# The order of the kernel products in an S5 output step: lag by lag over four row quadrants, or bank by bank

## The chip, the cores and the metric

The kernel runs on all 8 cores of one Trainium2 chip (two dies of four cores). Each core computes 8192 of the 65536 tokens by itself; the cores do not talk to each other. The metric is the device time of the slowest core, in microseconds (us).

## The reference

A decoder block on `x` of shape (32, 2048, 1024), one layer:

```
xn = rmsnorm(h); u_a, v_a, z_a, x_b, z_b, g_a, g_b = split(xn @ w_in)       # 6144 columns
y_a = gelu(u_a) * (tril(W_s) layernorm(gelu(v_a)) + b)  per chunk of 128;  y_a = (y_a * silu(z_a)) @ w_a_down
h_t = Abar h_{t-1} + Bbar x_b[t];  y_t = Re(C h_t) + D x_b[t]               # 32 groups of 16 channels, 64 complex states
y_b = gelu(y);  p, q = split(y_b @ w_glu);  y_b = (p * sigmoid(q) * silu(z_b)) @ w_b_down
h = h + (sigmoid(g_a) * y_a + sigmoid(g_b) * y_b) @ w_out;  out = rmsnorm(h)
```

The change touches the S5 part, the recurrence `h_t` and its output `y_t`. The kernel cuts a sequence into chunks of L = 4 steps. The state at a chunk's start goes through a scan. The output of a step is the sum of two parts: the inputs of the same chunk times short convolution kernels of lag 0 to 3 (`Kc`, with D in lag 0), and the state at the chunk's start times C and powers of Abar (`VV`).

## The kernel before, in words

A core works in 8 supersteps `st` of 1024 tokens, each in two halves `h` of 512 tokens. Weights come as blocks from HBM into a ring of five buffers (`ring`), read by TensorE as 128x128 tiles; `tile` (L318) is eight such matmuls of 512 columns into one PSUM bank, `tile4` (L324) is four. The order of work on each engine is written out by hand, one program for each engine, tied together by semaphores. TensorE's program for one superstep is:

1. XB, ZA and ZB tiles, with `states(0)` and `states(1)` in between (L334: the scan's inputs from `WS` and `ub`, four row quadrants next to each other, each into its own bank).
2. V products (L407) and U tiles, and spatial products (L341).
3. MID: the tiles `ga`, `ad`, `gb`. After entry 9 comes `s5_out(0)`, after entry 11 `states(2)` and after entry 21 `states(3)`. `ad` tiles are read by VectorE's L1058.
4. `glu(0)` to `glu(3)`, `s5_out(1)`, two GB tiles, `glu(4)` to `glu(7)` (L324 from `ub`).
5. END: the tiles `gb` and `bd`; then the output projection (L509).

`s5_out(h)` fills banks 4 to 7. Bank 4+s holds, in its four column quadrants of 32 partitions (T = 0 to 3), the output of half h. The partitions 32s to 32s+31 of `ub` are the input of bank 4+s. For each s it issues sixteen kernel products (L350, array tile 32x32 at row 32s and column 32T) with 512, 384, 256 and 128 columns for the lags tau = 0 to 3. Then it issues 32 output products (L356, array tile 128x32 at column 32T, 128 columns). It waits for GpSimd's `pool_h` at its start (the states in `hsh`). Its last matmul sets `pe_y`. On that ScalarE's `y_evict` waits, four activations (L705) that write the output back into `ub`. GpSimd's `unrotate` for the units 4 to 7 writes `hsh` anew once `s5_out(0)` has read it. `states(2)` and `states(3)` release the units 4 to 7 on VectorE (L972 to L986), which go on to GpSimd's `unrotate` (L1158 to L1173), which `s5_out(1)` needs. Both `states(2)` and `glu(4)` wait for `act_y`, the end of `y_evict`. GpSimd's L1238 makes `szb` from the gated outputs of `glu`.

In the first superstep the weights are loaded as float32 (`xin<-wblk`) and cast by ScalarE (L567) between its other work.

Of the kernel before, what the change touches and what calls it, by code (L numbers as in the profile page):

```python
# [20 lines left out]
L = 4  # L21
# [50 lines left out]
def build_program(nst=NST):  # L72
# [65 lines left out]
    def bank(i):  # L138
        return ps[:, 512 * i:512 * i + 512]
# [131 lines left out]
    def pe_program(pe):  # L271
# [31 lines left out]
        for st in range(nst):  # L303
# [40 lines left out]

            def s5_out(h):
                pe.wait_ge(pool_h, 8 * st + 4 * h + 4)
                for s in range(4):
                    for tau in range(L):
                        for T in range(4):
                            pe.matmul(bank(4 + s)[32 * T:32 * T + 32, NC_ * tau:512], lhsT=Kc[32 * s:32 * s + 32, T, tau, :],  # L350
                                      rhs=ub[32 * s:32 * s + 32, T, h, 0:NC_ * (L - tau)], start=(tau == 0), stop=False,
                                      tile_position=(32 * s, 32 * T), skip_group_check=True)
                    for j in range(L):
                        for ri in range(2):
                            for T in range(4):
                                ins = pe.matmul(bank(4 + s)[32 * T:32 * T + 32, NC_ * j:NC_ * j + NC_], lhsT=VV[:, 4 * T + s, j, ri, :],  # L356
                                                rhs=hsh[:, 4 * T + s, ri, :], start=False, stop=(ri == 1), tile_position=(0, 32 * T),
                                                skip_group_check=True)
                ins.then_inc(pe_y, 1)
# [68 lines left out]
            for m, (kind, ct, h, bk) in enumerate(MID):  # L428
                if m < 4:
                    pe.wait_ge(act_vn, 8 * st + 7 + m // 2)  # L430
                else:
                    pe.wait_ge(*mid_free(st, *last[bk]))
                last[bk] = (kind, ct, h, bk)
                if kind == "ad":
                    pe.wait_ge(dve_sp, 16 * st + 8 * h + 8)
                tile({"ga": GA, "ad": AD, "gb": GB}[kind], ct, h, gusz if kind == "ad" else xnT, bk).then_inc(pe_mid[kind], 1)

                for hd in {1: [0], 2: [1], 3: [2], 4: [3], 5: [4], 6: [5], 7: [6, 7]}.get(m, []):
                    if hd < 2:
                        pe.wait_ge(act_u, 16 * st + 15 + hd)  # L440
                        pe.wait_ge(act_vn, 8 * st + 8)
                    else:
                        pe.wait_ge(dve_sp, 16 * st + 5 + hd)
                    spatial(1, hd, 4 + hd % 4)
                if m == 9:
                    pe.wait_ge(dve_sp, 16 * st + 16)
                    if st == 0:
                        pe.wait_ge(dve_tab, 1)
                    s5_out(0)
                if m == 11:  # L450
                    pe.wait_ge(act_y, 8 * st + 4)
                    states(2)
                if m == 21:
                    pe.wait_ge(dve_scan, 8 * st + 6)
                    states(3)
# [12 lines left out]
            glu(2, 0, (act_gq, 8 * st + 1), (dve_gp, 8 * st + 1))  # L468
            glu(3, 2, (act_gq, 8 * st + 2), (dve_gp, 8 * st + 2))
            s5_out(1)  # L470
            pe.wait_ge(act_gq, 8 * st + 3)
            tile(GB, 3, 0, xnT, 0).then_inc(pe_mid["gb"], 1)
# [916 lines left out]
```

## Time and profile before

| | |
|---|---|
| Time, median of 3 runs | 2326.56 us (2325.15 to 2720.24) |
| Profiled execution | 2314.47 us, span 2312.9 us on the slowest core (2306.7 to 2312.9) |
| Busy: TensorE, VectorE, GpSimd, ScalarE | 93%, 57%, 40%, 37% |
| L350 (1024 kernel products), L356 (2048 output products), share of the chain | 2%, 2% |
| Mean granted TensorE clock, the two dies | 0.991, 0.989 of full speed |

Busy time is the time in which an engine had an instruction in flight. Matmuls overlap each other, so the chain of waits is the better measure of what a group of them costs: it goes from the last instruction back to what released each step, and gives each piece the time up to the next. "Issue" in it is time in which the engine waited for nothing that the profile shows.

### The profile page before, as it was taken

The page shows a single profiled execution, that of the slowest core. Times are in us where ns is not written, and L with a number is a line of the kernel's source. Part 1 is how long each engine was busy: PE and PEld are TensorE (multiplying, and loading weights), DVE is VectorE, ACT ScalarE, POOL GpSimd, SP SyncE. Part 2 cuts the span into 40 slices and gives each one's busy share as a digit, 9 for nine tenths or more (in the row PEclk, how much of TensorE's full clock was granted, in tenths as well). Part 3 has the DMA queues.
Part 4 walks back from the last instruction along what each step waited for, and adds up shares of the span by engine and source line. Part 5 has one row for each costly group of instructions (what it writes and reads, how often), then busy time and mean ns, then how long its engine had stood idle before and what let it go on. Part 6 is the DMA issues. An engine that isn't in the chain of part 4 may idle for free.

```text
span 2312.9 us, 44077 instructions; the slowest of 8 cores (2306.7 to 2312.9 us)
## 1 busy us (share of the span) xinstructions
PE 2162.4 (93%) x14948; PEld 1011.1 (44%) x14948; DVE 1309.0 (57%) x2126; ACT 853.9 (37%) x1250; POOL 933.2 (40%) x979
## 2 busy tenths in 40 slices
PE   0589979999999999999999999999999999999997
PEld 0244434444444444445444444444444444444443
DVE  4856717547375664736475473656647455664743
ACT  2456533542235312453235422354124532244223
POOL 4551423623345151741537133451517406272244
PEclk9999989999999999999999999999999999999999
DMA  6874885723364233724246143652338241451412
GB/s 211 253 228 134 263 216 166 233 67 111 118 215 132 83 111 115 260 73 129 96 151 228 49 134 102 191 174 83 105 116 261 77 126 59 171 169 43 138 56 100
DMA packets 91048, 332.18 MB, mean 144 GB/s; under 512 B 10448, under 2 KB 10448, under 8 KB 90832
## 3 DMA queue, kind: packets, MB, share of 16 engines
q1 hardware_dynamic: 61776, 224.46, 30.6%
q10 hardware_dynamic: 28800, 104.87, 14.6%
q8 instruction: 128, 2.10, 0.4%
q14 instruction: 88, 0.72, 0.1%
q0 software_dynamic: 256, 0.03, 0.1%
HBM read 276.86 MB, written 52.46 MB: 142 GB/s over the span
## 4 chain that ended last, share of the span: by engine, by line
PE 82%; DVE 7%; DMA 3%; issue 2%; ACT 2%; POOL 1%; ACTq 1%; another core or an unknown queue 0%; DVEq 0%; POOLq 0%; SPq 0%
PE ps L318 49%; PE ps L324 9%; PE ps L407 9%; PE ps L509 9%; DVE s5b L986 2%; PE ps L350 2%; PE ps L356 2%; DMA xin<-wblk 2%; PE ps L334 1%; PE ps L341 1%; DVE ps L974 1%; DVE s5b L972 1%; ACTq L605 1%; DVE xnT L952 1%; DVE vn L1058 1%
## 5 line engine op out<-in xcount | busy, mean ns | idle before, releaser
L318 PE MATMUL ps<-xnT,ring 128*128 128x512 bf16 x5120 | 1157.6, 380 | 74.0 <-DVE xnT L952 63.6
L318 PEld LDWEIGHTS ps<-xnT,ring 128*128 128x128 bf16 x5120 | 495.2, 98 | 659.0 <-issue 84.5
L627 ACT ACTIVATE gate<-ps 128x512 bf16<-128x512 f32 x384 | 226.8, 597 | 635.1 <-PE ps L318 619.7
L1158 POOL TENSOR_TENSOR s5b<-s5b,EC 128x1024 f32<-128x1024 f32 x64 | 150.7, 2354 | 422.9 <-DVE s5b L986 420.6
L318 PE MATMUL ps<-gusz,ring 128*128 128x512 bf16 x1024 | 234.1, 382 | 21.1 <-DVE vn L1058 21.0
L407 PE MATMUL ps<-wvo,xnT 128*128 128x512 bf16 x1024 | 231.7, 379 | 0.1
L509 PE MATMUL ps<-wvo,vn 128*128 128x512 bf16 x1024 | 222.3, 379 | 0.0
L1032 DVE BATCH_NORM_STATS2 bn<-ps 128x6 f32<-128x512 f32 x64 | 44.7, 699 | 283.0 <-ACT ps L670 282.8
L986 DVE TENSOR_TENSOR_SCAN s5b<-RHO,carry,ps 128x128 f32<-128x128 f32 x512 | 197.1, 458 | 11.4 <-DVE ps L977 11.4
L1224 POOL TENSOR_SCALAR mv<-mv 128x1 f32<-128x1 f32 x64 | 16.4, 257 | 359.1 <-DVE mv L1035 359.0
L318 PEld LDWEIGHTS ps<-gusz,ring 128*128 128x128 bf16 x1024 | 98.0, 98 | 144.0 <-issue 32.5
L1058 DVE SCALAR_TENSOR_TENSOR vn<-gate,ps 128x512 bf16<-128x512 bf16 x128 | 84.3, 679 | 132.6 <-PE ps L318 132.6
L1116 POOL TENSOR_SCALAR stat<-stat 128x1 f32<-128x1 f32 x64 | 36.2, 565 | 294.6 <-ACT junk L594 291.4
L1238 POOL TENSOR_TENSOR szb<-tq,szb 128x512 bf16<-128x512 bf16 x64 | 73.6, 1153 | 200.5 <-DVE tq L1070 200.5
L1160 POOL TENSOR_TENSOR s5b<-s5b,ES 128x1024 f32<-128x1024 f32 x64 | 150.4, 2351 | 9.2
L509 PEld LDWEIGHTS ps<-wvo,vn 128*128 128x128 bf16 x1024 | 100.2, 98 | 120.8
L1143 POOL TENSOR_TENSOR xin<-xin,fg_bc 128x1024 f32<-128x1024 f32 x64 | 150.5, 2357 | 1.5 <-ACT xin L599 0.4
L1070 DVE SCALAR_TENSOR_TENSOR tq<-gq,ps 128x512 bf16<-128x512 bf16 x64 | 43.9, 688 | 187.4 <-ACT gq L627 187.4
L407 PEld LDWEIGHTS ps<-wvo,xnT 128*128 128x128 bf16 x1024 | 99.0, 98 | 115.6 <-issue 1.0
L594 ACT ACTIVATE junk<-xin 128x1024 bf16<-128x1024 f32 x64 | 67.6, 1057 | 188.1 <-DVE xin L1007 185.3
L1088 DVE SCALAR_TENSOR_TENSOR tq<-gate,ps 128x512 bf16<-128x512 bf16 x128 | 87.4, 683 | 81.8 <-PE ps L324 67.5
L324 PE MATMUL ps<-ub,ring 128*128 128x512 bf16 x512 | 117.6, 389 | 12.0 <-ACT gate L627 9.6
(133 smaller groups left out, 2381.0 us busy)
## 6 DMA issues: line engine op xcount, KB each, us to landing
ring<-wsc SPq DMA_DIRECT2D x196, 512.0 KB, 4.1
xin<-x ACTq DMA_DIRECT2D x120, 512.0 KB, 5.5
xin<-wblk SPq DMA_DIRECT2D x72, 512.0 KB, 8.0
y<-xin SPq DMA_DIRECT2D x64, 512.0 KB, 4.7
s5b<-xT ACTq DMA_DIRECT2D x60, 512.0 KB, 5.3
wvo<-wsc SPq DMA_DIRECT2D x56, 512.0 KB, 7.2
wsc<-ring SPq DMA_DIRECT2D x28, 512.0 KB, 8.8
rs_bc<-rsd ACTq DMA_DIRECT2D x8, 512.0 KB, 12.7
```

The lines of the kernel that those rows point to most:

```text
L318: ins = pe.matmul(bank(bk), lhsT=w[:, 256 * k + o:256 * k + o + 128], rhs=rhs[:, k, 512 * h:512 * h + 512], start=(k == 0), stop=(k == 7))
L324: ins = pe.matmul(bank(bk), lhsT=w[:, 512 * k + o:512 * k + o + 128], rhs=rhs[:, k, 512 * h:512 * h + 512], start=(k == 0), stop=(k == 3))
L407: ins = pe.matmul(bank(pb + hf), lhsT=xnT[:, k, 128 * i:128 * i + 128], rhs=wvo[:, k // 2, o:o + 512], start=(k == 0), stop=(k == 7))
L509: ins = pe.matmul(bank(pb + hf), lhsT=yag[:, k, 128 * C:128 * C + 128], rhs=wvo[:, k // 2, o:o + 512], start=(k == 0), stop=(k == 7))
L627: act.activation(out=out, in_=bank(bk), func=func, scale=scale).then_inc(kind_act, 1)
L986: ins = dve.tensor_tensor_scan(out=b[:, s, ri, :], data0=RHO[:, q:q + 1].to_broadcast([128, NC_]), data1=a[:, s, ri, :], initial=carry[:, ...
L1058: dve.scalar_tensor_tensor(out=yag[:, ct, 512 * h:512 * h + 512], in0=gate[:, 2 * (ct % 4) + h, :], scalar=1.0, in1=bank(bk), op0=ALU.add, ...
L1088: dve.scalar_tensor_tensor(out=t, in0=gate[:, 2 * (ct % 4) + h, :], scalar=1.0, in1=bank(bk), op0=ALU.add, op1=ALU.mult).then_inc(dve_bd1, 1)
L1143: pool.tensor_tensor(out=x[:], in0=x[:], in1=fg_bc[:], op=ALU.mult).then_inc(pool_of, 1)
L1158: pool.tensor_tensor(out=a, in0=b, in1=ecb, op=ALU.mult).then_inc(pool_u1, 1)
L1160: pool.tensor_tensor(out=b, in0=b, in1=esb, op=ALU.mult).then_inc(pool_u2, 1)
L1238: pool.tensor_tensor(out=z, in0=tq[:, g % 2, :], in1=z, op=ALU.mult).then_inc(pool_gm, 1)
```

## The change

The loop over the banks s was the outer loop around both kinds of product. Now the kernel products stand in a nest of their own: lag, column quadrant, and innermost the bank with its row quadrant. All 64 of them come first. The loop over s with the 128 output products follows. The same matmuls write the same places. `start` (the first write of an accumulation) stays on lag 0 of every bank and column quadrant.

```
             def s5_out(h):
                 pe.wait_ge(pool_h, 8 * st + 4 * h + 4)
-                for s in range(4):
-                    for tau in range(L):
-                        for T in range(4):
+                for tau in range(L):
+                    for T in range(4):
+                        for s in range(4):
                             pe.matmul(bank(4 + s)[32 * T:32 * T + 32, NC_ * tau:512], lhsT=Kc[32 * s:32 * s + 32, T, tau, :],
                                       rhs=ub[32 * s:32 * s + 32, T, h, 0:NC_ * (L - tau)], start=(tau == 0), stop=False,
                                       tile_position=(32 * s, 32 * T), skip_group_check=True)
+                for s in range(4):
                     for j in range(L):
                         for ri in range(2):
                             for T in range(4):
```

## Rows read from the trace of the kernel before

**Rows 1.** The page, busy time of each engine, share, instructions.

```profile
PE 2162.4 (93%) x14948; PEld 1011.1 (44%) x14948; DVE 1309.0 (57%) x2126; ACT 853.9 (37%) x1250; POOL 933.2 (40%) x979
```

**Rows 2.** The page, chain that ended last, by engine and by line.

```profile
PE 82%; DVE 7%; DMA 3%; issue 2%; ACT 2%; POOL 1%; ACTq 1%; another core or an unknown queue 0%; DVEq 0%; POOLq 0%; SPq 0%
PE ps L318 49%; PE ps L324 9%; PE ps L407 9%; PE ps L509 9%; DVE s5b L986 2%; PE ps L350 2%; PE ps L356 2%; DMA xin<-wblk 2%; PE ps L334 1%; PE ps L341 1%; DVE ps L974 1%; DVE s5b L972 1%; ACTq L605 1%; DVE xnT L952 1%; DVE vn L1058 1%
```

**Rows 3.** Waits of TensorE, whole span: us in total, times, longest.

```profile
PE ps L318 <- DVE xnT L952: 63.6, 1, 63.6
PE ps L318 <- DVE vn L1058: 21.0, 16, 1.7
...
PE ps L324 <- ACT gate L627: 9.6, 1, 9.6
```

**Rows 4.** Chain of waits, 1072 to 1088 us: start, us, what.

```profile
1072.08 1.73 PE ps L318 x8
...
1077.71 0.65 PE ps L350 x16
1078.36 0.56 PE ps L356 x32
...
1082.00 0.56 PE ps L356 x32
1082.56 3.60 PE ps L318 x16
1086.16 1.00 PE ps L334 x64
```

**Rows 5.** Timeline of TensorE, 1077.60 to 1077.66: start, us, line, shapes, count.

```profile
1077.64 0.40 PE L350 MATMUL ps<-ub,Kc 32*32 32x512 bf16 x4
```

**Rows 6.** Groups by form, L350: busy us, mean ns, idle before.

```profile
L350 PE MATMUL ps<-ub,Kc 32*32 32x512 bf16 x256 | 25.5, 388 | 0.0
...
L350 PE MATMUL ps<-ub,Kc 32*32 32x128 bf16 x256 | 15.1, 218 | 0.0
```

**Rows 7.** Chain of waits in the first superstep, both calls.

```profile
244.61 0.48 PE ps L350 x5
245.08 2.30 issue
...
299.36 19.79 DMA xin<-wblk
...
331.62 0.21 issue
```

**Rows 8.** Chain of waits, first call of the seventh superstep.

```profile
1889.23 0.65 PE ps L350 x16
...
1892.13 0.47 issue
...
1896.43 4.71 PE ps L318 x14
```

**Rows 9.** The page, the queue of TensorE's instructions: packets, MB, share.

```profile
q8 instruction: 128, 2.10, 0.4%
```

**Rows 10.** Stretch of one call: busy of engines, then clock, DMA share, GB/s.

```profile
1077.70:1082.56 4.86, 4.86 (x194) 3.08 (x194) 0.88 (x2) 0.00 (x0) 0.00 (x0) 1.00 0.02 3
```

**Rows 11.** Timeline of ScalarE, 1082 to 1085: first and last of four.

```profile
1082.67 0.60 ACT L705 ACTIVATE ub<-ps 128x512 bf16<-128x512 f32 x1 [8.17 <-PE ps L356]
...
1084.11 0.62 ACT L705 ACTIVATE ub<-ps 128x512 bf16<-128x512 f32 x1
```

**Rows 12.** Timeline of GpSimd, 1129 to 1146.

```profile
1129.05 0.21 POOL L1173 TENSOR_TENSOR carry<-s5b 128x4 f32<-128x4 f32 x1
...
1144.83 1.15 POOL L1238 TENSOR_TENSOR szb<-tq,szb 128x512 bf16<-128x512 bf16 x1 [0.58 <-DVE tq L1070]
```

**Rows 13.** Stretch at the lower clock in the seventh superstep (columns as in rows 10).

```profile
1892.80:1899.60 6.80, 6.80 (x98) 3.30 (x91) 0.00 (x0) 2.07 (x4) 0.00 (x0) 0.50 0.09 12
```

More of the change, by code:

```diff
@@ L346, in s5_out @@
                 pe.wait_ge(pool_h, 8 * st + 4 * h + 4)
-                for s in range(4):
-                    for tau in range(L):
-                        for T in range(4):
+                for tau in range(L):
+                    for T in range(4):
+                        for s in range(4):
                             pe.matmul(bank(4 + s)[32 * T:32 * T + 32, NC_ * tau:512], lhsT=Kc[32 * s:32 * s + 32, T, tau, :],
@@ L352, in s5_out @@
                                       tile_position=(32 * s, 32 * T), skip_group_check=True)
+                for s in range(4):
                     for j in range(L):
```

## The prediction

> **What bounds the kernel now.** I read the page's busy shares first [rows 1]: TensorE is busy 2162.4 of 2312.9 us. Then the chain of waits [rows 2]: 82% of the span is TensorE's own work, and the two lines that the change reorders, L350 and L356, have 2% each. Then TensorE's waits over the whole span [rows 3]. Apart from the first one (63.6 us, the start), they are short. Sixteen waits of 1.3 us for VectorE's L1058 are the largest group. No wait is for a DMA. So TensorE works back to back in all supersteps but the first, and time taken out of it there shortens the run, as long as the engines behind it keep up.
>
> One call of `s5_out` in the chain [rows 4] is four times the same pair: L350 x16 in 0.65 us, L356 x32 in 0.56 us, 4.84 us in all. There are 16 calls (8 supersteps, 2 halves).
>
> **What the reordering does to one call.** The instructions are the same 64 kernel products (L350) and 128 output products (L356), each with its weight load. Only the order changes; no wait, DMA or other engine's program is touched.
>
> *Where the 0.65 us go.* Eight full products of 512 columns take 1.73 us [rows 4], so 128 columns stream in 54 ns. The sixteen kernel products of a bank are four lags with 512, 384, 256 and 128 columns. If the four column quadrants of a lag stream together, the lags need (4+3+2+1) x 54 = 540 ns, and 0.11 us of the 0.65 is left. The timeline says that they do go together: four products of 385 ns are over after 0.40 us [rows 5], so their starts are about 5 ns apart. The mean durations by form fall from 388 to 218 ns between 512 and 128 columns, 57 ns for each 128, about the same stream rate [rows 6]. The 32 output products are eight groups of four, 8 x 54 = 432 ns, and 0.13 us of the 0.56 is left. I read the two remainders as the price of changing the shape of the array, from 32x32 to 128x32 and back.
>
> *After.* For each lag and column quadrant the four row quadrants stand next to each other, so sixteen products of one lag use sixteen different quarters of rows and columns, and write four banks.
> - Kernel products, if all sixteen stream together: 540 ns of columns once, in place of four times; 0.11 us of shape change once; and the sixteen starts at about 4 ns each delay the last by some 0.04 us more than four starts do. That is 0.69 us in place of 4 x 0.65 = 2.60. Saved: 1.91 us.
> - Output products: 4 x 432 ns and one 0.13 us, in place of four. Saved: 0.39 us; the first remainder already includes the exit to the next tile, so I count three of 0.12: 0.35 us.
> - Sum: 2.26 us a call, 4.84 to 2.58; times 16 is 36.1 us.
>
> *The unknown is whether sixteen go together.* The trace has both halves of it. Column quadrants overlap (above). Row quadrants overlap in `states` at L334: 64 products in 1.00 us [rows 4], which is sixteen groups of four at 54 ns and 0.13 us of shape change. Four rows by four columns is nowhere in this trace. The bounds: at best 0.69 us, at worst each column quadrant waits for the one before, and the kernel products still need 4 x 540 ns. I take the best, because both rows nearest to it show full overlap. Even the 128-column lag, in which sixteen starts must fit into 54 ns, has room by the spacing of [rows 5] (16 x 4 = 64 ns, 0.01 us over).
>
> **What it loses: the supply of instructions.** In the first call the chain has 2.30 us of "issue" in the middle of L350 [rows 7], in the second 0.21 us in L356 [rows 7], and in the first call of the seventh superstep 0.47 us in L350 [rows 8]. TensorE waits there for nothing that the profile shows. The instruction queue moved 128 packets in 2.10 MB [rows 9], while TensorE ran 2 x 14948 loads and products: some 234 of them for each packet. A call issues 384, so it holds 1.6 packets. I take the stalls to be late packets. If a packet lands at its own time, what is saved ahead of the stall is lost again in a longer stall:
> - The stalls at about the 101st product of 192 (first call, seventh superstep): 2.64 us of the call lie ahead of it now, about 1.2 us after. 1.45 us lost, twice.
> - The stall near the 171st: 2.1 us lost.
> Together 5.0 us. Then, in the other 13 calls, a packet's worth of 117 pairs is used in 1.6 us in place of 2.95. Nothing in the trace tells how fast a packet comes when it is asked for; it did in 2.95 us without a stall in most calls. The bounds are 0 and 13 x 0.6 x 1.35 = 10.5 us. I take 1.5 us, near the lower end, since the packets themselves are on the move for a small part of the time (0.4% of 16 engines) and DMA is nearly idle around the calls (share 0.02) [rows 10].
>
> The Trainium skill, "Runtime: NRT & Kernel Launch", Instruction fetch mechanics, says that instructions come in blocks of 16 KiB (256 instructions), fetched while the current ones run, and that crossing a block is mostly hidden. The trace agrees on the size (2.10 MB in 128 packets is 16.4 KB each), and shows three crossings that were not hidden. By the rule alone nothing would be lost: 36.1 us, 2290.5; by the rows 6.5 us less.
>
> **What stands behind the calls.** ScalarE's four `y_evict` activations wait for the end of the call, as the first of them does for 8.17 us [rows 11]. They take 2.06 us (1082.67 to 1084.73), beside two tiles of 3.5 us on TensorE, before `states(2)` or `glu(4)` needs them. They start earlier with the call's end, so the cover of 1.4 us stays. The units on VectorE and the unrotations on GpSimd start after `states(2)`, thus after the first call, and move with it; GpSimd's last write for the second call is over at 1129.26, 13.4 us before TensorE gets there at 1142.7 [rows 12]. `szb` from GpSimd is ready at 1145.98 [rows 12], and its first reader stands behind the second call (it ends at 1147.9), two tiles of GB and four of `glu`: 2.3 us less between them does no harm. The 1.3 us waits at L1058 [rows 3] follow from `states(3)` and stay. In the first superstep a wait of 9.6 us for ScalarE (`gate`) follows the first call [rows 3]; the chain there goes from TensorE's tiles over ScalarE's casts and 19.79 us of weight DMA [rows 7]. If DMA alone paces it, the first call's gain of 0.8 us that is left is lost too; that is inside the range.
>
> **Sum.** 36.1 - 5.0 - 1.5 = 29.6, so 30 us. The profiled execution took 2314.47 us with a span of 2312.9, and would take 2284.5. The median of the three runs shown is 2326.56, 12.1 us more than the profiled one; I move it by the same 30 us: 2296.5. That is 1.3%. The verdict's bound of 2% (about what a measurement of this kernel can tell from no change) is 46.5 us, and all of L350 is only 41.6 us (16 x 2.60).
>
> **Rivals.**
> - *The sixteen don't go together* (12%). Products of one column quadrant in four rows overlap as in `states`, but the next column quadrant waits for them. The kernel products keep 4 x 540 ns, and only three double shape changes go: 3 x 0.24 = 0.72 us a call, 11.5 us, 2315. For it: no row shows a 4x4 group. Against it: rows and columns each overlap fully alone.
> - *Starts are spaced wider* (6%). If products start at least 25 ns apart, 64 of them need 1.6 us plus 0.11. The call then saves 0.9 + 0.35 us, the whole 20 us: 2307. Against it, 64 products of L334 in 1.00 us are at most 14 ns apart, and by [rows 5] about 5. The Trainium skill, "TensorE: Matmul & The Clock Gate", Part 1, states such a floor of about 25 ns from start to start, however small the product. The trace disagrees with it: by [rows 5] the step is a fifth of that.
> - *Instruction supply takes more* (12%). 36.1 - 5.0 - 10.5 = 20.6 us is left, and 2306; with other packets that now come late too, 2310. For it: three stalls are there already, and the call uses instructions nearly twice as fast.
> - *TensorE's clock falls, and the run gets slower* (5%). In the seventh superstep the clock was at its lower level (granted 0.50, 1.2 GHz in place of 2.4) from 1892.8 to 1899.6, right after the 0.47 us stall inside the call [rows 8, 13]. The price: the call took 7.20 us in place of 4.84, 0.47 of them stall, so 1.89; the next 14 tile products took 4.71 in place of 3.02, so 1.69; 3.6 us together. If longer stalls after the change drop the clock in the calls, each fall costs more than the 2.26 us gained. From ten falls of the 16 calls on (36.1/3.6) it is slower; with all 16, 57.6 - 36.1 = 21.5 us slower, 2348. Against it: `states` runs such short products at full clock, and the clock row of the page shows only nines.
> - *More than 2% faster* (3%): it would need a gain beyond the whole of L350, by something that the trace doesn't show.
> That the order on the engine isn't changed at all I leave out: TensorE runs L350 and L356 in the order of the program [rows 4].
>
> **How the numbers follow.** My forecast, 2289 to 2304, has 62%. Supply (2306 to 2310), spacing (2307) and no overlap (2315) add 30%. Range 2286 to 2317: the best call with no supply loss at all gives 2290.5, and a few us are for the move between executions. Outside lie the clock and the gain past 2%. Faster by over 2%: 0.04; slower by over 2%: 0.02, since even the clock rival stays at 0.9%; within 2%: 0.94.
>
> **What will show it.** In the chain of a middle superstep, L350 x64 in one piece of about 0.7 us, and L356 x128 in about 1.9 us; 2.6 us a call. L350 at 2.2 us would be the first rival, at 1.7 the second. "Issue" pieces inside L356 would be the third, and granted clock 0.5 around 240, 327, 537 and so on the fourth. The waits of TensorE other than these should be the same to 3 us. I am wrong if the time behind the calls grows: a wait at L324 for `ub`, or at L318 for `gate`, that takes up what the call gave.

## The result: 2306.03 us, two thirds of one per cent less

| | before | changed |
|---|---|---|
| Median of 21 runs, us | 2325.15 (2314.97 to 2720.24) | 2306.03 (2298.17 to 2681.46) |
| Ratio to before, 95% interval | | 0.9934 [0.9914, 0.9954] |
| Profiled execution, us | 2314.47, span 2312.9 | 2312.74, span 2311.1 |
| Spans of the cores, us | 2306.7 to 2312.9 | 2290.1 to 2311.1 |

The ratio is a gain of 15.3 us (0.0066 x 2325). I had forecast 30. The highest times in brackets are of executions in which a whole die of the chip ran at a lower clock; every ratio and time given below leaves those out.

The two profiled spans differ by 1.8 us only, and that misleads. The list of the cores says why. It gives the span and mean granted clock of each core of the changed kernel:

```profile
core 1: 2311.1 us, clock 0.965
...
core 5: 2293.9 us, clock 0.990
...
core 7: 2290.1 us, clock 0.991
```

The slowest core is one of a pair (0 and 1) that had a clock of 0.81 in part of the first superstep. The section on the hardware comes back to it. To see what the change did I compare core 7 with core 7: a mean clock of 0.991 in both kernels, 2306.7 us before and 2290.1 us after.

The page of the changed kernel, for its slowest core: busy time by engine, then the chain that ended last.

```profile
PE 2149.8 (93%) x14948; PEld 1005.6 (44%) x14948; DVE 1307.0 (57%) x2126; ACT 854.2 (37%) x1250; POOL 930.8 (40%) x979
...
PE 81%; DVE 7%; DMA 3%; issue 3%; ACT 2%; POOL 1%; ACTq 1%; another core or an unknown queue 1%; DVEq 0%; POOLq 0%; SPq 0%
```

The instructions are the same in number [rows 1]. TensorE's share of the chain went from 82 to 81%, and "issue" from 2 to 3% [rows 2]. Part of TensorE's work has turned into waiting for nothing that the profile shows.

A call that nothing disturbs, in the chain of waits of core 7 (start us, us, what):

```profile
1338.94 3.45 PE ps L318 x16
1342.39 0.85 PE ps L350 x60
1343.25 1.90 PE ps L357 x128
1345.15 3.56 PE ps L318 x16
```

The call is now 0.85 + 1.90 = 2.75 us in the chain, where it was 4.84 [rows 4]. So 2.1 us are saved, as the new order should. And a call in the third superstep, from the same core and view:

```profile
807.75 0.85 PE ps L350 x60
808.60 1.68 PE ps L357 x112
810.27 1.17 issue
811.44 0.41 PE ps L357 x16
```

After 112 output products TensorE stands still for 1.17 us, and more than half of the gain is gone. TensorE's waits over the whole span of core 7 (us in total, times, longest) show how often:

```profile
PE ps L318 <- DVE vn L1059: 20.9, 16, 1.7
PE ps L357 <- issue: 16.1, 11, 3.9
```

In the kernel before, core 7 had in this view only two of this kind inside the calls:

```profile
PE ps L350 <- issue: 3.3, 2, 3.1
```

The sixteen waits for VectorE [rows 3] are what they were, 21.1 us before on this core and 20.9 after.

**The account of core 7.** I take each call from the start of the last tile product before it to the start of the first one behind it, counted from TensorE's instruction records. A clean call took 5.16 us and takes 3.06. Over 16 calls that would be 33.6 us. The sixteen calls together went from 87.9 to 67.7 us, 20.2 less. The difference to 33.6 is waits inside the calls, 4.5 us before and 18.5 after (0.6 us is left, in smaller gaps). Core 7 gained more than most: core 5 went from 89.0 to 68.6, and the mean of the eight cores from 89.1 to 70.8, 18.4 less. The span fell by 16.6 us and not by 20.2, since core 7 came to its first call 4.4 us later than in the profile before (239.0 and 243.4), ahead of anything that the change touches. The eight cores reach it at 237 to 248 us in the profile before, and at 240 to 247 in this one.

The question of the experiments is therefore: what are these waits, and would the order give 33 us without them?

### The profile page after: what moved, and what is told of

Read it like the earlier page. It is cut to its first block, busy times and chain, and to the rows that moved or that the text cites. A ratio compares the mean times of both kernels' runs of the same rounds, so it can differ in the third digit from the quotient of the medians.

```text
span 2311.1 us, 44077 instructions; the slowest of 8 cores (2290.1 to 2311.1 us)
## 1 busy us (share of the span) xinstructions
PE 2149.8 (93%) x14948; PEld 1005.6 (44%) x14948; DVE 1307.0 (57%) x2126; ACT 854.2 (37%) x1250; POOL 930.8 (40%) x979
## 4 chain that ended last, share of the span: by engine, by line
PE 81%; DVE 7%; DMA 3%; issue 3%; ACT 2%; POOL 1%; ACTq 1%; another core or an unknown queue 1%; DVEq 0%; POOLq 0%; SPq 0%
PE ps L318 49%; PE ps L324 10%; PE ps L510 9%; PE ps L408 8%; DVE s5b L987 2%; PE ps L357 1%; DMA xin<-wblk 1%; PE ps L334 1%; PE ps L341 1%; DVE ps L975 1%; DVE s5b L973 1%; DVE xnT L953 1%; ACTq L606 1%; DVE vn L1059 1%; DMA rsd<-rs 1%
## 5 line engine op out<-in xcount | busy, mean ns | idle before, releaser
L318 PE MATMUL ps<-gusz,ring 128*128 128x512 bf16 x1024 | 236.7, 385 | 18.4 <-DVE vn L1059 18.3
L510 PE MATMUL ps<-wvo,vn 128*128 128x512 bf16 x1024 | 227.9, 386 | 0.0
L1225 POOL TENSOR_SCALAR mv<-mv 128x1 f32<-128x1 f32 x64 | 16.4, 256 | 359.5 <-DVE mv L1036 353.4
L1059 DVE SCALAR_TENSOR_TENSOR vn<-gate,ps 128x512 bf16<-128x512 bf16 x128 | 84.4, 679 | 125.2 <-PE ps L318 125.1
```

Of the source, the lines that this page charges most:

```text
L318: ins = pe.matmul(bank(bk), lhsT=w[:, 256 * k + o:256 * k + o + 128], rhs=rhs[:, k, 512 * h:512 * h + 512], start=(k == 0), stop=(k == 7))
L510: ins = pe.matmul(bank(pb + hf), lhsT=yag[:, k, 128 * C:128 * C + 128], rhs=wvo[:, k // 2, o:o + 512], start=(k == 0), stop=(k == 7))
L1059: dve.scalar_tensor_tensor(out=yag[:, ct, 512 * h:512 * h + 512], in0=gate[:, 2 * (ct % 4) + h, :], scalar=1.0, in1=bank(bk), op0=ALU.add, ...
```

## Where the waits fall: the thought behind the experiments

The instruction records of core 7 give for each wait the product at which TensorE stood (1 to 64 kernel products, 65 to 192 output products of the call). Calls are numbered superstep.half:

| call | 1.1 | 1.2 | 2.1 | 2.2 | 3.1 | 4.1 | 6.2 | 7.1 | 7.2 | 8.1 | 8.2 |
|---|---|---|---|---|---|---|---|---|---|---|---|
| product | 149 | 171 | 163 | 184 | 176 | 190 | 110 | 102 | 124 | 116 | 137 |
| us | 4.16 | 3.16 | 1.21 | 1.61 | 1.38 | 1.44 | 0.56 | 1.84 | 0.74 | 1.99 | 0.37 |

The other cores wait at the same products, up to 1.7 us more or less. In call 7.1 only cores 1, 2 and 7 wait, and the short waits at 124 and 137 are missing on one and on two cores. A 12th place, 97 in call 5.2, has 0.1 to 0.9 us. From superstep to superstep the place moves by 13 or 14 products.

TensorE has 32763 instructions in this trace (loads, products, waits and a handful at the start), and they came in 128 packets of 16.4 KB, as before [rows 9]: 256 in each. A superstep has 4069 of them. That is 27 short of 16 x 256, so each packet border falls 27 instructions, or 13.5 products, later in the next superstep. Counted from the first instruction in the trace, all eleven waits of the table stand 186 or 187 instructions behind a multiple of 256. So one place in each packet fits them all. I call it the border; whether it is the packet's very edge or up to 70 instructions away from it the count does not tell.

A call has 384 instructions, so one or two borders fall into it. A border between product 97 and 198 brought a wait, but for call 7.1 on five cores; one at 90 or earlier brought none. The later it lies, the more of the 256 instructions ahead of it are short products: three quarters at 97, all from 128 on. 256 instructions of the old call took 4.84 x 128/192 = 3.2 us, which was just late now and then (0.52 us in the seventh superstep). In the new call they take 1.8.

The trace has the packets themselves too. From the start of call 7.1 on core 7 to the end of its wait (1874.0 to 1877.1 us) DMA moved a single packet, and it was one of instructions:

```profile
DMA packets 1, 0.02 MB, mean 5 GB/s; under 512 B 0, under 2 KB 0, under 8 KB 0
...
q8 instruction: 1, 0.02, 1.9%
```

By its record it ran from 1874.71 to 1875.64, and TensorE went on at 1877.09, 1.45 us later. The same holds elsewhere. The traces of this case, all runs and all cores, have 566 waits of over 0.5 us inside calls, and 565 of them end 1.1 to 1.7 us after an instruction packet has ended (median 1.4), though such a packet comes only once in 18 us. The five cores that do not wait in call 7.1 had the same packet moved 5.3 to 6.3 us ahead of the call; on the three that wait it started 0.8 to 0.9 us behind the call's start. A packet takes 0.9 us or more to move, and with the 1.4 us behind it TensorE went on, in the first calls of supersteps 2 to 8, 3.1 us after the call's start at the earliest. Why a packet is moved ahead of the call in one case and only within it in another the traces do not show.

The last place is even behind the call. In the chain of core 7, call 3.2:

```profile
873.21 1.90 PE ps L357 x128
875.11 1.19 PE ps L318 x5
876.29 0.95 issue
```

This theory (late instruction packets, placed by the count of instructions) stood against these: the waits belong to the new order's products themselves (banks or array tiles in conflict, other engines' traffic at these times), or the missing gain is the clock's.

## Experiments

All edits are against the changed kernel, but for the ninth. "Sum of calls" is that of core 7, counted as above (before 87.9, changed 67.7).

**1. Kernel products first, but bank by bank.**

```
-                for tau in range(L):
-                    for T in range(4):
-                        for s in range(4):
+                for s in range(4):
+                    for tau in range(L):
+                        for T in range(4):
```

> All 64 kernel products ahead of the 128 output products, but still bank by bank (s outermost): only the changes of array shape go, the sixteen of a lag don't meet. Theory (instructions come late): kernel products in one piece of 4 x 0.54 + 0.11 = 2.3 us, an undisturbed call 0.7 us shorter than before; waits of the kind called issue inside the output products, in the same calls and at the same product numbers as after the change (97th to 190th), but shorter, 0 to 0.8 us, since the first 64 products take 1.5 us longer; their sum 3 to 5 us over the run. Time 11.5 - 4 = 7 us less than before, ratio about 0.997. Rival (the waits come from packing sixteen products of one lag): no issue waits beyond those of before, 11 us less, ratio 0.995.

Measured: 0.9948 [0.992, 0.9976], the number that the rival gave, but not its sign, a call without new waits: the waits came at the same products (149, 171, 163, 184, 176, 190, 97, 116). They were smaller than with the change, 11.8 us, and more than the 3 to 5 expected. The sum of calls is 70.7. The chain of core 7:

```profile
1339.06 1.44 PE ps L350 x53
1340.50 1.90 PE ps L357 x128
```

A clean call takes 3.65 us, 0.59 more than with the lags outermost, and not the 1.4 more that four banks one after the other would cost: the kernel products' starts span 1.29 us, where 4 x 0.54 is 2.2. Why, the records of L350 in the first 0.4 us of this call show (duration ns min/median/max, first and last start, forms):

```profile
L350 PE MATMUL ps<-ub,Kc x20: 267/321/385, 1339.0 to 1339.4; 32*32 32x512 bf16 x8, 32*32 32x384 bf16 x8, 32*32 32x256 bf16 x4
```

In the program the first twenty products are four each of 512, 384, 256 and 128 columns of bank 0, then four of 512 of bank 1. What had started is eight of 512, eight of 384, four of 256 and none of 128. The second bank's row quadrant does not wait until the first one's lags are through. So the mechanism of the change is smaller than I had put it: most of the 2.10 us comes from putting the kernel products in one piece (1.51, fewer shape changes and the overlap of neighbouring banks together), and 0.59 from going lag by lag. The call's gain was twice the 0.7 us expected, which is why the ratio lies below the 0.997 expected in spite of the longer waits.

**2. The bank before the column quadrant inside a lag.**

```
                 for tau in range(L):
-                    for T in range(4):
-                        for s in range(4):
+                    for s in range(4):
+                        for T in range(4):
```

> As after the change, but inside a lag the column quadrants are innermost and the row quadrants outside them. Theory (sixteen different tiles of the array stream together, in whatever order they are issued): the same 0.70 us from the first to the last kernel product, the same waits, ratio 0.993 as for the change. Rival (the row quadrants have to be neighbours): kernel products back at 2.2 us, call 1.5 us longer than after the change, ratio 0.996 to 0.998.

Measured: 0.9935 [0.9903, 0.9966], kernel products in 0.70 us, nine waits inside the calls and every one at one of the change's places, 16.8 us in all, sum of calls 66.8. That the row quadrants stand "next to each other" is worth nothing by itself; the lag as the outer loop is.

**3. The same program, 64 instructions later.**

```
+        for _ in range(64):
+            pe.wait_ge(dve_ones, 1)
```

(64 waits that are always fulfilled, in the set-up of TensorE's program; lines move by two.)

> The changed kernel with 64 more waits for a semaphore that has long been set, at the very start of TensorE's program, in time in which it idles anyway. Nothing else is changed: all later instructions stand 64 places further on. Theory (blocks of 256 instructions arrive late when two block borders are met within one call): every border is met 32 products earlier in its call. The issue waits move from products 149, 171 (first superstep), 163, 184, 176, 190, 102, 124, 116, 137 to 117, 139, 131, 152, 144, 158, those of the second calls of supersteps 6 and 7 and the first calls of supersteps 7 and 8 nearly vanish (crossings at 78, 92, 70, 84), and new ones stand at product 166 in the second call of superstep 3, 179 in the second of superstep 4, 171 in the first of superstep 5 and 185 in the first of superstep 6. Sum of the waits, and the time, within 3 us of the change's. Rival (the waits come from the call itself: PSUM, the array, the states in hsh): same calls and same products as after the change.

Measured: two times only, 2317.04 and 2304.72 us, too few for a ratio. Every wait moved by 32 products, as expected: 117, 139, 131, 152, 144, 166, 158, 179, 171, 185, and there is none in the seventh and eighth superstep. Core 7, calls 3.1 and 3.2:

```profile
805.43 1.23 PE ps L359 x80
806.66 1.42 issue
808.08 0.85 PE ps L359 x48
...
870.24 1.56 PE ps L359 x102
871.80 1.36 issue
873.16 0.57 PE ps L359 x26
```

The first stands at product 64 + 80 = 144 instead of 176. In the second call the wait that had been behind the call has come into it. The waits sum to 21.0 us, 2.5 more than with the change. One that I had not listed stands between the last product of call 5.2 and the next tile (border at 192, 2.9 us). With it the sum of calls is 73.6, 5.9 more than with the change, where I had expected 3 at most. Same work, same order, same data: what moves is only the count of instructions ahead of it. That settles that the places are those of the packet borders, and no conflict between products.

**4. The second call's kernel products ahead of `glu(3)`.**

```
+            pe.wait_ge(dve_scan, 8 * st + 8)
+            s5_kernel(1)
             ...
-            s5_out(1)
+            s5_state(1)
```

(Between the two, one `glu` tile of eight products.)

> As after the change, but the second call of each superstep is cut in two: its 64 kernel products go ahead of glu(3) (they only need the banks free, which is 13 us earlier), its 128 output products stay. A glu of 1.73 us with 16 instructions stands between. Theory: the late blocks get 1.7 us more, so the issue waits of the second calls (3.2, 1.6, 0.6, 0.7, 0.4 us on core 7) shrink to below 0.3 us apart from the first superstep's (1.5 us); one more double change of array shape costs 8 x 0.25 = 2 us. Sum 3 us less than the change. Rival (waits belong to output products as such): waits unchanged, 2 us more than the change.

Measured: 0.9888 [0.9838, 0.9937]. The waits of the second calls at 110, 124 and 137 are gone; that at 183 fell to 0.2 to 0.5 us on seven cores (1.59 on core 7), that at 170 in the first superstep stayed (1.1 to 3.6). The first calls, left as they were, kept theirs in supersteps 1 to 4 and 8; in 7.1 only core 1 waits. On core 7 they grew (3.17 in place of 1.99 us in call 8.1), so that its waits still sum to 18.1 us, where 3 less was expected; on the other seven cores they sum to 13.5 to 15.6, against 17.6 to 22.6 with the change. The direction is that of the theory. The ratio, of three runs, is 10.7 us better than the change's, more than the 5 us or so by which the waits fell; the rest stays open.

**5. Borders put where they don't hurt.**

```
+        for _ in range(143):
+            pe.wait_ge(pool_mask, 1)
...
+                if 10 <= m < 36:
+                    pe.wait_ge(pool_mask, 1)
...
+                if e < 1:
+                    pe.wait_ge(pool_mask, 1)
```

(143 fulfilled waits ahead of the first superstep, and 27 single ones between the tiles of each: a superstep is 4096 instructions, and the borders lie at products 78 and 86 in every call.)

> The changed kernel with waits for a semaphore that is set since the start, put in so that a superstep of TensorE's program has 4096 instructions in place of 4069 (26 single ones between the first and the second call, one after it), and 143 more before the first superstep. Every call then meets its block borders at product 78 or 86 and again only behind its end. Theory (instruction blocks come late if a call meets its border between products 93 and 191, since the block before was entered at the call's start): no issue waits in any of the 16 calls, also not in the first superstep (4.2 and 3.2 us on core 7 after the change); each call 3.06 us from the last tile before it to the first behind it; 11 us less in superstep 2 to 8, up to 7 us less in the first, less some 1 us for the added waits: 15 us less than the change, ratio to before 0.987. Rival (waits belong to the call, or each added instruction costs its 0.1 us): waits as after the change, time 0 to 20 us longer (8 x 27 x 0.1).

Measured: **0.9832 [0.9774, 0.989]**, three times from 2280.65 to 2285.86 us. One wait inside a call is left on core 7, 1.25 us in the first. Against the expectation the first superstep is not free of them: seven of the eight cores wait there, 1.0 to 3.1 us at 78 or 86. In the other seven supersteps no core does. The sum of calls is 50.9 us. The chain of core 7:

```profile
1061.44 0.85 PE ps L353 x60
1062.29 1.90 PE ps L360 x128
1064.19 0.01 issue
1064.20 3.61 PE ps L321 x16
```

**6. The counter-test: 239 fulfilled waits at the start in place of 143,** so the borders lie at 158 and 166 in every call.

> As the aligned kernel, with 239 in place of 143 waits before the first superstep: every call meets a block border at product 158 or 166. Theory: an issue wait of 1.2 to 2.0 us at just this product in every one of the 16 calls, longer in the first superstep; 25 us more than the aligned kernel, about 10 us more than the change, ratio to before 0.998. Rival: same as the aligned kernel.

Measured: 0.9948 [0.9919, 0.9977]. A wait at product 158 or 166 in all 16 calls, 25.5 us; sum of calls 75.1, which is 24.2 more than in experiment 5. Core 7, TensorE's waits, and then the chain in the fourth superstep:

```profile
PE ps L360 <- issue: 22.0, 16, 3.9
```

```profile
1074.39 1.45 PE ps L360 x94
1075.84 1.33 issue
1077.17 0.68 PE ps L360 x34
```

These two kernels differ by 96 idle instructions ahead of the first superstep, and by 1.2% of the time, 27 us. The sums of calls, as the mean of the eight cores, differ by as much: 79.9 and 52.1.

**7. Bank by bank (as in 1) with the borders of experiment 5.** It asks whether the slower order would win once supply is out of the way, as it would if the dense order cost clock.

> Kernel products ahead of the output products but bank by bank, with the same added waits as the aligned kernel. Against the aligned kernel it shows what the order lag by lag is worth by itself, free of late instructions. Theory: no issue waits; calls of 3.65 us, 0.59 us longer than aligned; 16 x 0.59 = 9.4 us more than the aligned kernel, ratio 0.991. Rival (the packing of sixteen is what lets TensorE's clock fall to 0.81 in the first superstep): faster than the aligned kernel or equal.

Measured: 0.985 [0.9772, 0.9927]. No wait in any call of core 7, 3.65 to 3.72 us a call, sum 59.0, 8.1 us more than in 5. The times do not tell 5 and 7 apart (2286.49 and 2287.85 against 2280.65 to 2285.86, intervals overlap); the records do, and they go against the clock.

**8. The changed kernel again, on the chip of 5 to 7.**

> The changed kernel itself beside the others, on the same chip. Both theories: issue waits at the same products as in its first trace, ratio to before 0.993.

Measured: two times, 2305.54 and 2303.73 us, no ratio; on the same chip experiment 5 took 22 us less. The same products wait, but for the two short waits of calls 7.2 and 8.2, which core 7 does not have this time; sum of calls 69.1.

**9. The kernel before with the waits of experiment 5.**

> The kernel before, bank by bank, with the same added waits as the aligned kernel. Theory (blocks come late only if the call uses instructions faster than they come): the order before uses 256 instructions in about 3.1 us and waits little, so there is little to win: the waits of the first superstep (3.4 and 0.4 us on core 7, 3.2 and 2.9 on core 3) and some 0.5 us later on go; 4 to 6 us less than before, ratio 0.998. Rival (the added waits help whatever the order, for instance by keeping the clock up or by shifting transfers): 12 to 20 us less, ratio 0.992 to 0.995, as much as they gave the changed kernel.

Measured: 0.9968 [0.9936, 0.9999]. No wait in a call of core 7; sum 82.9 in place of 87.9. These 5.0 us are what the theory gives; the interval of the ratio alone would still let the rival's 0.995 stand. Core 7:

```profile
1075.28 0.56 PE ps L359 x32
1075.84 0.65 PE ps L353 x16
1076.50 0.56 PE ps L359 x32
1077.06 3.57 PE ps L321 x16
```

This is the fair opponent of experiment 5. On even ground the order is worth 82.9 - 50.9 = 32.0 us by the calls, and 0.9968 against 0.9834 (below) by the times, 0.0134 x 2321 = 31 us.

**10. Experiment 5 again, beside 9 on one chip.**

> The aligned kernel once more, since few of its runs could be compared. Theory: no issue waits after the first superstep, ratio to before 0.983 to 0.987.

Measured: **0.9834 [0.9808, 0.9859]**, 2280.72 to 2283.08 us, sum of calls 51.0 with one wait in the first superstep (1.32 us at product 86). This version beats both kernels: by the ratios it is some 38 us below the one before and 23 below the change.

## Why the prediction was right in its range and wrong in its sum

- *The sixteen go together.* Right. Kernel products start within 0.70 us (0.69 forecast) and are 0.85 us in the chain with the way out. The first rival (2.2 us) is refuted, and so is the wider spacing: 64 starts in 0.70 us are 11 ns apart on average. The rule of "TensorE: Matmul & The Clock Gate", Part 1 of the Trainium skill, that I had weighed there (no less than about 25 ns from start to start) does not hold between products in different parts of the array.
- *Shape changes.* Right: 4 x 0.56 [rows 4] to 1.90 is 0.34 us, where I had 0.35.
- *The call.* 2.26 us forecast, 2.10 measured; I had left no way out behind the one block of kernel products. 2.6 us over 16 calls.
- *Stalls that were there already.* I had 5.0 us for three of them. Measured on core 7: the first call 3.68 to 4.16, the second 0.35 to 3.16, the seventh superstep 0.52 to 1.84; 4.6 us. The total was right, its division less so. I had also misread the first: the stall of the first call [rows 7] stands in the last bank, at product 149, and not at about the 101st as the one of the seventh superstep. By my own reckoning it would lose 2.0 us and not 1.45.
- *Supply in the other 13 calls: the step that failed.* I wrote "I take 1.5 us" between bounds of 0 and 10.5. It is 9.3 us (18.5 less the 9.2 of the three above). The mechanism was right and the size wrong, by a choice that I argued from the small share of time that the packets move [rows 9] and from idle DMA [rows 10]. That is throughput; what counts is when a packet is there. In call 7.1 DMA was idle but for this one packet, and TensorE waited 1.84 us. I also spread the loss evenly, while it comes or not by where the border falls, and the call in [rows 4] was one where it fell well. The stalls of [rows 7, 8] were at three different products, which should have told me that the place moves from call to call, and that other places would come up once the packets were used faster.
- *The cover behind the calls.* Right. ScalarE's four copies start with the call's end and take 2.06 us as before [rows 11]; the waits for L1059 did not grow (20.9 us), nor did one for `szb` (2.5 and 2.6). In the first superstep the wait for `gate` went from 13.5 to 15.8 us on core 7, so some of the gain of its first call came back there; that superstep gained little anyway (its two calls 14.9 and 13.5 us).
- *The sum.* 33.6 - 4.6 - 9.3 = 19.7, against 20.2 measured by the calls of core 7, 18.4 by those of the mean core and 15.3 by the times. The last 3 us I can't settle. A pair of cores at clock 0.81, as in the profiled execution, may be part of it: six of the changed kernel's 19 runs that count have a core with a mean clock below 0.97 and took 2317.5 us on average, the other 13 took 2304.8, and the six raise the mean of all by 4.0 us. Of 34 executions of the kernel before, taken beside the experiments, two have one.
- *Third rival, supply takes more (2306 to 2310).* This is what happened, by its sign ("issue" pieces inside the output products) and in its time.
- *Fourth rival, the clock.* Its mechanism is there and small. On core 3 a wait of 2.36 us in call 2.1 is followed by this:

```profile
551.61 2.36 issue
553.98 0.62 PE ps L357 x29
554.60 5.25 PE ps L318 x16
```

  Sixteen products of a tile take 5.25 us in place of 3.56, 1.7 more, as I had priced it [rows 8]; the granted clock from 555 to 558 is 0.50, the lower level of 1.2 GHz. It befell five calls of the profile behind the first superstep, on cores 3, 4 and 6, each time right behind a wait of 1.8 us or more. "Against it" the prediction put that the clock row of the page shows only nines; it has an 8 in the first superstep. In experiment 5, without waits, none follows after 360 us. So some of what the alignment gives back may be clock.

The Trainium skill, "Runtime: NRT & Kernel Launch", Instruction fetch mechanics, says that the next block is fetched while the current one runs, and that a crossing is mostly hidden. Experiments 3, 5 and 6 agree with the first half: one packet comes for each 256 instructions, and whether it is in time goes by how long those ahead of it last. The second half did not hold where they are short products: 256 of them take 1.8 us, and the crossing was not hidden in 11 of the changed kernel's 16 calls.

## What to carry to other kernels

A stretch of very short instructions can be limited by how fast new ones arrive: count them, and where 256 would take under some 3 us, price a wait of 1 to 2 us, by the calls here, for each packet border in its later part ("issue" in the middle of one line of the chain is the sign; that it ends right behind a packet of the instruction queue, and that it moves with the number of instructions ahead, is the proof). Compare two orders of the same work at their best alignment; a few fulfilled waits between long tiles shift the borders, and were worth more here (23 us) than the change had shown by itself (15 us). Keep work of one array shape in one block: that gave 1.5 of the 2.1 us a call, the fine order within the block 0.6.

## What the runs showed of the hardware

- *Products overtake each other.* In experiment 1 products for another row quadrant started ahead of those that stand before them in the program. This is why bank by bank took 1.29 us and not 2.2.
- *Late instruction packets.* Mostly 0.3 to 2.6 us each in supersteps 2 to 8 (the longest is 3.8, call 3.1 on core 5 in experiment 8), up to 6.3 us in the first, where the weights are loaded (call 1.1 on core 0 in experiment 1). Each ends some 1.4 us after its packet.
- *A granted clock of 0.81 on two cores.* Core 1 of the changed kernel in two stretches of the first superstep (us, busy of each engine and count, clock, DMA share, GB/s):

```profile
256.00:316.00 60.00, 57.41 (x279) 23.87 (x276) 34.52 (x60) 24.77 (x33) 33.46 (x31) 0.81 0.95 206
334.00:418.00 84.00, 81.97 (x492) 35.05 (x490) 40.80 (x53) 26.69 (x41) 24.74 (x23) 0.81 0.54 179
```

  and core 7 in the same:

```profile
256.00:316.00 60.00, 48.85 (x332) 22.26 (x320) 35.15 (x61) 26.91 (x35) 33.50 (x31) 0.97 0.95 227
334.00:418.00 84.00, 78.42 (x392) 35.52 (x382) 47.65 (x58) 31.52 (x46) 31.74 (x29) 1.00 0.64 205
```

  The span of core 1 is 21 us longer than that of core 7. Core 0 had 0.81 and 0.80, the other cores 0.94 and more; in the profile of experiment 3 it was cores 4 and 5. The Trainium skill, "TensorE: Matmul & The Clock Gate", Part 1, tells of a current limiter that takes a whole die to 13/16 (0.81) of the clock once three of its cores run dense matmuls. The figure agrees. The pattern does not: it was one pair of cores, in the stretch with the weights' DMA, while core 7 had 1.00 in the second of them, and in supersteps 2 to 8, with matmuls on all eight cores, no core of this profile was at 0.81. What sets it off, and whether the change makes it likelier, stays open.
